# Attention scores of the hybrid stages: one float32 product, or three products of high and low halves

### What is the reference?

```python
def nsa_mixer(q, k_c, v_c, k_s, v_s, k_w, v_w, gates, ...):   # 8 query heads, 2 key heads, 64 wide
    q = q.reshape(Bn, S, G, R, d) * (d ** -0.5)
    ...
    def query_block(i):                                         # 128 queries
        ...
        ss = jnp.einsum('bqgrd,bgqnld->bgrqnl', qb, k_sel).reshape(Bn, G, R, Q_BLOCK, span)
        p_sel = masked_softmax(ss, m_sel)...
        o_sel = jnp.einsum('bgrqnl,bgqnld->bqgrd', p_sel, v_sel)
        ...
        sw = jnp.einsum('bqgrd,bkgd->bgrqk', qb, kwb)
        p_win = masked_softmax(sw, m_win)
        o_win = jnp.einsum('bgrqk,bkgd->bqgrd', p_win, vwb)
        o = gb[..., 0:1] * o_cmp + gb[..., 1:2] * o_sel + gb[..., 2:3] * o_win
```

### Which lines change?

From the third step on (m >= 2) the scores are three float32r products, as in the projections: high query by high key, high query by low key, low query by high key. The high halves are copies on ScalarE, the low ones subtractions on VectorE: three query tiles and two key tiles in each hybrid stage. The first two steps keep the plain product. The halves lie in tiles that earlier work of the stage has left; `wk_r(u)` is the same place as `wk(u)` with the type float32r.

```diff
--- before.py
+++ after.py
@@ -408,6 +408,9 @@
         def al(m):
             return AL[:, m * T:(m + 1) * T]
 
+        def wk_r(u):
+            return ah(u) if u < NF else al(u - NF)
+
         def modc(l, o, k, n=1):
             return MOD[:, l * 48 + o * 8 + k:l * 48 + o * 8 + k + n]
 
@@ -482,7 +485,8 @@
 
             w1 = 23 * T + SM2["w1k"][0]
             W0 = WK[:, 20 * T + 1120:23 * T]
-            H.update(C1=C1, PERM=C1[:, 0:128], CAUS=C1[:, 128:256], COS=C1[:, 256:768], SIN=C1[:, 768:1280],
+            H.update(QHI=[None, wk_r(4), wk_r(5), wk_r(43)], QLO=[None] + [wk_r(9 + i) for i in range(3)],
+                     KHI=[wk_r(16), wk_r(18)], KLO=[wk_r(17), wk_r(19)], C1=C1, PERM=C1[:, 0:128], CAUS=C1[:, 128:256], COS=C1[:, 256:768], SIN=C1[:, 768:1280],
                      DEC=[C1[:, 1280 + 512 * i:1792 + 512 * i] for i in range(4)], CMPM=C1[:, 3328:3456],
                      CMPN=C1[:, 3456:3584], VAB=[wk(16 + c) for c in range(4)],
                      VSW=[WK[:, 20 * T + 280 * c:20 * T + 280 * c + 280] for c in range(4)],
@@ -1539,15 +1543,23 @@
 
                     r, kt_ = m // 2, (14, 15)[m % 2]
                     masks = []
-                    w.wait_ge(("caus", s), ("pj", s, QC[r]), ("pj", s, kt_))
+                    if m < 2:
+                        w.wait_ge(("caus", s), ("pj", s, QC[r]), ("pj", s, kt_))
+                        terms = [(wk(QC[r]), wk(kt_))]
+                    else:
+                        w.wait_ge(("caus", s), ("qlo", s, r), ("klo", s, m % 2))
+                        qh, ql, kh, kl = H["QHI"][r], H["QLO"][r], H["KHI"][m % 2], H["KLO"][m % 2]
+                        terms = [(qh, kh), (qh, kl), (ql, kh)]
                     for qt in ((3,), (2, 0), (1,))[part]:
-                        for g in range(2):
-                            b, wd, p0 = ps["qk", s, m, part, g], 128 * (qt + 1), 64 * g
-                            w.wait_ge(*ps.before("qk", s, m, part, g))
-                            o = b[:, 128:512] if qt == 2 else b[:, 0:wd]
-                            e.matmul(o, wk(QC[r])[p0:p0 + 64, 128 * qt:128 * qt + 128], wk(kt_)[p0:p0 + 64, 0:wd],
-                                     start=qt != 0, stop=False, skip_group_check=True)
-                            masks.append(o[:, wd - 128:wd])
+                        for t, (q_, k_) in enumerate(terms):
+                            for g in range(2):
+                                b, wd, p0 = ps["qk", s, m, part, g], 128 * (qt + 1), 64 * g
+                                w.wait_ge(*ps.before("qk", s, m, part, g))
+                                o = b[:, 128:512] if qt == 2 else b[:, 0:wd]
+                                e.matmul(o, q_[p0:p0 + 64, 128 * qt:128 * qt + 128], k_[p0:p0 + 64, 0:wd],
+                                         start=qt != 0 and t == 0, stop=False, skip_group_check=True)
+                                if t == 0:
+                                    masks.append(o[:, wd - 128:wd])
                     for o in masks:
                         mm = e.matmul(o, H["IR"], H["CA"], start=False, stop=True, skip_group_check=True)
                     mm.then_inc(pe_done.did(("qk", s, m, part)))
@@ -2164,6 +2176,14 @@
                         f, sc = (ACT.Gelu_apprx_tanh, 1.0) if m in U else (ACT.Silu, 1.0) if m in GB else (ACT.Copy, 0.125)
                         w.wait_ge(("proj", s, i), *ah_free(s))
                         e.activation(wk(m), ps["proj", s, i][:], f, scale=sc).then_inc(act_done.did(("pj", s, m)))
+                    if m in QC[1:]:
+                        r = m - QC[0]
+                        w.wait_ge(("pj", s, m), ("rs", s, r - 1, 3) if r < 3 else ("pj", s, m))
+                        e.activation(H["QHI"][r], wk(m), ACT.Copy).then_inc(act_done.did(("qhi", s, r)))
+
+                def key_high(br):
+                    w.wait_ge(("pj", s, 14 + br), ("rv", s, 1, 3), ("sgp", s, 1))
+                    e.activation(H["KHI"][br], wk(14 + br), ACT.Copy).then_inc(act_done.did(("khi", s, br)))
 
                 def pieces(at):
                     for what, *x in sorted(HYB_PIECES.get(at, ()), key=lambda piece: piece[0] == "cs"):
@@ -2257,6 +2277,7 @@
 
                 scores(0, 0)
                 scores(0, 1)
+                key_high(0)
                 halve_to(BASE[s] + 21 + AHEAD)
                 gsrc = WK[:, 20 * T:20 * T + 1120].rearrange("p (c x) -> p c x", c=4)[:, :, 256:280]
                 w.wait_ge(("vs", s, 3))
@@ -2274,6 +2295,7 @@
                         if i in (1, 3) and m < 7:
                             scores(m + 1, (i + 1) // 2)
                     if m == 0:
+                        key_high(1)
                         halve_to(BASE[s] + 23 + AHEAD)
                     if m % 2:
                         r = m // 2
@@ -3261,10 +3283,23 @@
                         e.tensor_tensor(lo, ps["so", s, r][:], hi.bitcast(F32), ALU.subtract).then_inc(
                             dve_done.did(("nsl", s, r)))
 
+                def key_low(br):
+                    w.wait_ge(("khi", s, br), ("sgp", s, 1))
+                    e.tensor_tensor(H["KLO"][br], wk(14 + br), H["KHI"][br].bitcast(F32), ALU.subtract).then_inc(
+                        dve_done.did(("klo", s, br)))
+
+                def query_low(r):
+                    w.wait_ge(("qhi", s, r), ("cs", s, 1))
+                    e.tensor_tensor(H["QLO"][r], wk(8 + r), H["QHI"][r].bitcast(F32), ALU.subtract).then_inc(
+                        dve_done.did(("qlo", s, r)))
+
                 scores(0, 0)
                 scores(0, 1)
                 pieces(15)
                 halve_to(BASE[s] + 21 + AHEAD)
+                key_low(0)
+                for r in range(1, 4):
+                    query_low(r)
                 for c in range(4):
                     w.wait_ge(("vp", s, 1, c))
                     e.tensor_copy(VSW[c], ps["vp", s, 1, c][:, 0:280]).then_inc(dve_done.did(("vs", s, c)))
@@ -3291,6 +3326,8 @@
                         halve_to(BASE[s] + 23 + AHEAD)
                     if m < 7:
                         normalise(m + 1)
+                    if m == 0:
+                        key_low(1)
                 low_parts(7)
                 norm_with_mean(s, (s - HYB0) // 2, 2)
```

### What does the profiler show before the change?

How to read it: one execution, slowest core, us unless ns; L and a number is a source line. 1 busy time by engine, 2 the same in 40 slices (tenths; PEclk the granted TensorE clock), 3 DMA queues, 4 the chain that set the end, 5 groups by cost and what they waited for, 6 DMA issues and landing times.

```text
span 3358.1 us, 44370 instructions
## 1 busy us (share of the span) xinstructions
PE 3325.5 (99%) x18731; PEld 2693.0 (80%) x18731; DVE 1983.2 (59%) x2906; ACT 1373.9 (41%) x2103; POOL 31.1 (1%) x68
## 2 busy tenths in 40 slices
PE   9999999999999999999999999999999999999998
PEld 7888878888888888886788888767888887588887
DVE  6554687675546653435564425586765465777644
ACT  4232367443324332326543322365543243654433
POOL 0000003000000000000000000000000000000000
PEclk9999999999999999999999999999999999999999
DMA  5444430244443432231122224111333242023221
GB/s 201 144 147 148 133 119 3 95 143 140 150 144 119 163 113 95 91 100 38 38 94 95 96 99 146 68 39 53 98 101 101 94 144 69 14 82 101 94 101 63
DMA packets 94375, 342.33 MB, mean 102 GB/s; under 512 B 10464, under 2 KB 13024, under 8 KB 93664
## 3 DMA queue, kind: packets, MB, share of 16 engines
q1 hardware_dynamic: 94176, 339.49, 30.3%
HBM read 337.35 MB, written 2.10 MB: 101 GB/s over the span
## 4 chain that ended last, share of the span: by engine, by line
PE 90%; DVE 6%; ACT 3%; issue 1%; DMA 0%; SPq 0%; POOL 0%; DVEq 0%; ACTq 0%; POOLq 0%
PE ps L825 22%; PE ps L827 21%; PE ps L826 21%; PE ps L951 2%; PE ps L952 2%; PE ps L955 2%; PE ps L1000 1%; PE ps L1002 1%; PE ps L1001 1%; DVE SPL L2363 1%; PE ps L976 1%; PE ps L978 1%; PE ps L977 1%; PE ps L1548 1%; ACT SPH L1641 1%; DVE SML L3231 1%
## 5 line engine op out<-in xcount | busy, mean ns | idle before, releaser
L2363 DVE TENSOR_TENSOR SPL<-RAW,SPH 128x1024 fp32r<-128x1024 f32 x521 | 634.4, 1223 | 870.7 <-ACT SPH L1641 870.3
L1641 ACT ACTIVATE SPH<-RAW 128x1024 fp32r<-128x1024 f32 x521 | 547.0, 1056 | 972.8 <-PE ps L827 869.2
L825 PE MATMUL ps<-HH,SPH 128*128 128x512 f32 x2312 | 909.9, 394 | 1.3 <-DVE SPL L2363 1.2
L827 PE MATMUL ps<-HH,SPL 128*128 128x512 f32 x2312 | 900.0, 389 | 0.0
L826 PE MATMUL ps<-HL,SPH 128*128 128x512 f32 x2312 | 899.9, 389 | 0.0
L825 PEld LDWEIGHTS ps<-HH,SPH 128*128 128x128 f32 x2312 | 433.9, 188 | 102.5 <-issue 10.8
L826 PEld LDWEIGHTS ps<-HL,SPH 128*128 128x128 f32 x2312 | 434.0, 188 | 92.4 <-issue 3.6
L827 PEld LDWEIGHTS ps<-HH,SPL 128*128 128x128 f32 x2312 | 433.9, 188 | 90.8
L825 PE MATMUL ps<-AH,SPH 128*128 128x512 f32 x996 | 389.0, 391 | 0.6 <-DVE AH L2715 0.6
L827 PE MATMUL ps<-AH,SPL 128*128 128x512 f32 x996 | 387.6, 389 | 0.0
L826 PE MATMUL ps<-AL,SPH 128*128 128x512 f32 x924 | 359.5, 389 | 0.0
(11 more groups left out here) (587 smaller groups left out, 4326.3 us busy)
## 6 DMA issues: line engine op xcount, KB each, us to landing
RAW<-in_ws SPq DMA_DIRECT2D x521, 512.0 KB, 3.3
RAW<-in_wa SPq DMA_DIRECT2D x96, 512.0 KB, 3.5
WK<-in_sm SPq DMA_DIRECT2D x2, 2784.0 KB, 9.4
WK<-in_cst SPq DMA_DIRECT2D x2, 1664.0 KB, 7.2
out<-X SPq DMA_DIRECT2D x16, 128.0 KB, 1.8
X<-in_x SPq DMA_DIRECT2D x7, 256.0 KB, 7.3
WK<-in_sm SPq DMA_DIRECT2D x1, 768.0 KB, 4.9
RAW<-in_ws SPq DMA_DIRECT2D x2, 256.0 KB, 4.7
```

The costliest lines, as they stand in the source:

```text
L825: e.matmul(out, wh, rhs[0], start=start, stop=False)
L827: mm = e.matmul(out, wl, rhs[0], start=False, stop=stop)
L1641: e.activation(SPH[:, q:q + 1024], RAW[:, r:r + 1024], ACT.Copy).then_inc(hi_ready.did(("hi", n)))
L2363: e.tensor_tensor(SPL[:, q:q + 1024], RAW[:, r:r + 1024], SPH[:, q:q + 1024].bitcast(F32), ALU.subtract).then_inc(lo_ready.did(("lo", n)))
```

### How long did it take before?

| | |
|---|---|
| median of 3 runs | 3356.64 us (3356.08 to 3372.22) |
| profiled execution | 3359.93 us, span 3358.1 us |
| TensorE matmuls busy | 3325.5 us, 99% of the span, 18731 instructions |
| VectorE busy | 1983.2 us, 59% |
| ScalarE busy | 1373.9 us, 41% |
| chain that ended last | TensorE 90%, VectorE 6%, ScalarE 3% |
| granted TensorE clock | 0.996 of full speed |

### Did it help?

About level: a run takes 0.33% more time than it did.

The kernel after the change takes 3367.03 us (median of 21 runs, 3363.08 to 3387.29), the kernel before 3356.32 us (21 runs, 3354.86 to 3372.22): ratio 1.0033, 95% interval 1.0023 to 1.0043. It is slower by about 11 us, a third of a per cent.

What follows compares the result with a forecast made beforehand. TensorE was taken as close to the limit in the attention steps; -3 us from cheaper scores and +2 us from copies and subtractions gave -1 us, so 3355.5 us was predicted, between 3345 and 3368 us.

Steps and rivals of the forecast that it cites:

- a sum of -1 us: Whole kernel: -3 us from 12 steps' scores plus +2 us from added copies and subtractions, so no change.
- most of it hides, about 1 us of each stage shows: Each hybrid stage: 3.2 us of ScalarE copies and 3.4 us of VectorE subtractions mostly hide; +2 us in all.
- the price of the products: Scores of an attention step: some 2.5 us instead of 2.76 us, if both head groups run side by side.
- My strongest counter-case, 3373 us: Row halves don't overlap and subtractions hold up each stage's first steps: 3373 us; slower by over 0.5% given 0.10.
- its 9 us of products that don't overlap: Attention steps: six products one after the other take 3.5 us a step, +9 us over 12 steps.
- the 7 us for subtractions that hide nowhere: First steps of each hybrid stage: subtractions hold them up by their full 3.4 us, +7 us in all.
- the second term of the sum that failed: Scores in 12 attention steps: likeliest -0.3 us a step, about -3 us in all, able to reach the end.
- its high busy share as the limit: Hybrid stages' attention loop: TensorE, busy 9.38 of 10 us, is close to being the limit.

### Why was the prediction wrong?

**The outcome and its main cause.** I forecast no change, by a sum of -1 us, and the kernel became 11 us slower (ratio 1.0033, interval 1.0023 to 1.0043). The time, 3367 us, lies inside the range I gave, 1 us below its upper end. The main cause is four of the five subtractions of a stage that make the low halves. They stand on VectorE directly ahead of the copies that free the PSUM banks of the token projection, and TensorE waited 2.7 us in the first hybrid stage and 2.4 us in the second for these copies. With all subtractions left out, and the products (all of the high halves then) and the copies of the high halves kept, the kernel took 3356.7 us (ratio to before 0.9996, interval 0.9981 to 1.0010). With plain scores put back and the subtractions kept it took 3369.2 us. With the four subtractions only moved to a later place on VectorE, where they hold up the scores of the second step by 1.3 us, it took 3361.9 us.

**The step that failed: "most of it hides, about 1 us of each stage shows".** I set 3.4 us of subtractions in a stage, four of the five ahead of the value copies, against a TensorE that was projecting tokens meanwhile, and booked 2 us for both stages, without a row of VectorE's queue in that stretch. TensorE's waits for the value copies were 5.1 us in both stages, against 0.3 us before. VectorE had no room there: from 2844 to 2848 us it was busy for 3.93 of 4 us before the change. In the trace before, the chain of waits of the second hybrid stage ran on VectorE alone from 2835.3 us up to the projection that needed the banks, and ended like this (start us, us, what):

```profile
2847.35 3.40 DVE SPL L2363 x3
2850.75 1.44 DVE WK L3270 x4
...
2852.23 0.50 PE ps L825
```

The value copies (line 3270) were done 0.3 us after TensorE was ready for the bank (line 825). What is put ahead of them on VectorE is then waited for nearly in full: with 2.41 us of subtractions there the wait was 2.4 us. In the first stage of that trace VectorE had 1.55 us of idle time in the stretch, since TensorE had come late out of a low clock; after the change, with the clock at 1.00 there, VectorE had none and the wait was 2.7 us.

**A term that was missing: the clock.** Behind the wait TensorE's granted clock was 0.57 over 4 us in both stages, that is, mostly at its lower level of 1.2 GHz. The 24 products of the last projection then took 7.35 us (2218.36 to 2225.71 us) and 7.34 us (2872.91 to 2880.25 us) where before they took 5.60 us (2203.89 to 2209.49 us) and 5.74 us (2852.23 to 2857.97 us): 1.75 and 1.60 us more. Waits of 5.1 us and 3.35 us of slow clock make 8.45 us, beside the 8.4 us by which the two hybrid stages got longer between the two traces. The rest about cancels: two falls of the clock ahead of the subtractions, 1.6 us each, one in the first stage before and one in the second stage after; up to 1 us more ahead of the second attention, where a copy on ScalarE delays an eviction, and some tenths less in the steps. The medians differ by 10.7 us; the 2 us beyond the traces' 8.4 us I can't place from one profiled execution of each. How much of the medians' difference is clock is not shown either: it falls in some executions and not in others.

**The clock and the skill.** The Trainium skill, "TensorE: Matmul & The Clock Gate", Part 1, says that the clock depends on how busy the engine has been of late. The trace agrees as far as it goes: the fall came behind an idle stretch in both stages. The length of the wait doesn't settle it, though: with plain scores put back, a wait of 2.7 us was followed by a clock of 1.00 and one of 2.5 us by 0.57, and ahead of the first scores of a stage waits of 1.2 us were followed by 0.57 in the first stage before and by 1.00 in the second.

**What was right: the price of the products.** I expected the scores of an attention step at some 2.5 us in place of 2.76 us, with the two head groups side by side in the two halves of the array's rows. They took 2.44 us. Six products of 512 columns in 0.89 us are 0.15 us each, where a product over all 128 rows takes 0.23 us, so the halves do overlap, in part. The Trainium skill, "TensorE: Matmul & The Clock Gate", Part 3, says that products in different row groups run at the same time; the trace agrees in part, with 0.89 us against 6 x 0.23 = 1.38 us one after the other. My strongest counter-case, 3373 us, was nearer to the measured time than my forecast, but its 9 us of products that don't overlap did not come; of it only the 7 us for subtractions that hide nowhere came near, with 5.1 us of waits, and the 3.35 us of slow clock were not in it.

**Where the gain of the products went.** Twelve steps at 0.32 us are 3.8 us, and I counted 3 us of it. It hardly came through: this is the second term of the sum that failed. Two steps took 19.27 us before (the scaling on VectorE, line 3247, starts at 2237.03 and again at 2256.30 us) and 19.05 us after (2253.53 and 2272.58 us, line 3269). The chain of waits of such a pair after the change shows the reason (start us, us, what):

```profile
2264.44 0.89 PE ps L1559 x4
...
2265.59 1.29 DVE SML L3253 x2
...
2268.78 1.93 ACT WK L2262 x8
...
2272.58 2.47 DVE WK L3269 x8
...
2275.09 0.66 PE ps L1575 x4
```

The pair's chain passes through the scores only for part of its length, and then through VectorE's maxima, ScalarE's exponentials and VectorE's scaling. TensorE was busy for 9.38 of 10 us there before and for 9.07 us after: what it saved became waiting. I had read its high busy share as the limit, though VectorE and ScalarE stood in the same chain. Over the six steps of a stage that have the new products, from the scaling of the second step to that of the eighth, the time went from 57.7 us to 57.5 us, and to 57.1 us with all subtractions left out. So of 1.9 us saved on TensorE in a stage 0.6 us came through at best, 1.2 us in both stages, and the fifth subtraction, which lies within these steps, took most of that back. The whole kernel's time is too uncertain to tell 1.2 us from nothing.

### What carries over to other kernels?

Before work is put on an engine with a moderate mean load, look at its load in that stretch, and in the chain of waits at what stands behind the place in its queue: VectorE was busy for 59% of the kernel and for 3.93 of 4 us there, and 2.4 us of work ahead of four bank-freeing copies cost waits of 2.4 and 2.7 us. A wait forced on TensorE may be paid twice, once as idle time and once in products at half clock. And a busy share of TensorE above 90% doesn't make it the limit of a loop in which another engine ends the chain of each round: a cheaper product there only lengthens its wait.

### What I had not expected of the hardware

A wait of only 2.4 us was followed by products at the lower clock, 0.43 us each instead of 0.23 us, and so was, in some executions, a wait of 1.2 us. Splitting plain float32 products of 64 rows into three float32r products each saved 0.32 of the 2.76 us of a step's scores, 12%. The two row halves of the array overlapped only in part: a product of 512 columns came to 0.15 us, where a full halving of 0.23 us would give 0.12 us.
